# Two chained transformer blocks: zeros, norm columns, a bias table and the last gate/up columns handled differently

### What is the reference?

```python
q = rms_norm(q.reshape(B, S, H_MOBA, HEAD_DIM), q_g)
k = rms_norm(k.reshape(B, S, H_MOBA, HEAD_DIM), k_g)
...
mod = jax.nn.silu(c) @ w_ada + b_ada
h = rms_norm(x, norm_g) * (1 + scale) + shift
```

```python
gate, up = jnp.split(x @ w_gu, 2, axis=-1)
return (jax.nn.silu(gate) * up) @ w_down
```

### What does the change do?

Zeros from ScalarE, norm rows, an earlier table, merged columns.

1. **Zeros.** `turn_heads` takes two scale columns instead of zeroed tiles: ScalarE writes all 128 partitions of both halves, each with a column that is nonzero in 64 partitions only (`head_rows`, or the halves of `gp`). GpSimd's `zeros` goes.
2. **Norm rows.** The heads' norm weights are loaded as rows by ScalarE's queue (one load for each name, twice the 64 values side by side) and turned with the others; `columns` and `cg` go. VectorE makes `gp` with six small operations. Only the first two thirds of `b_ada` are loaded as rows, in two loads.
3. **Constants.** The ones leave `cst` and are written by GpSimd; `cst` is loaded by ScalarE's queue behind the last copy of the turned x, ahead of product "z". The head rows come as a small load from the same array.
4. **Blocks of products at the start.** `keep_busy(n)` issues n float32 products of 128 x 256 whose results nobody reads: five behind the first pair of row sums, three behind the turns of x.
5. **Bias table.** Its 16 loads move to the feed-forward before the mixer, in pairs, each behind the evacuation of one of the first eight products. `nab` and `G` move to the end of the mixer's memory.
6. **Merged columns.** The last 256 gate columns and the last 256 up columns make one product of 512; its slabs are loaded in two halves. ScalarE and VectorE evacuate gate and up from one bank.

```diff
+    for r in range(2):
+        c[r, C_ROWS + 64 * r:C_ROWS + 64 * r + 64] = 1.0
...
-        def gemm(g, x, k0, key, src, n0, n, by, head=1, tail=1, between=None, mid=None, roll=0, soon=None):
+        def gemm(g, x, k0, key, src, n0, n, by, head=1, tail=1, between=None, mid=None, roll=0, soon=None,
+                 two_sides=False):
...
+            if two_sides:
+                wv = src.rearrange("(c p) (g f) -> p c g f", p=128, g=2)
+                wide = slice(n0, n0 + n // 2)
...
-            w.wait_ge(*at("cst"))
+            w.wait_ge(*at("ones"))
...
+        def keep_busy(n):
+
+            w.wait_ge(*at("x"))
+            for _ in range(n):
+                mm(banks[0][:, 0:256], ident, h[:, 0, 0:256], True, True)
...
         turn_row(0, 0)
         turn_row(0, 1)
+        keep_busy(5)
         list(rows_of_ada(0, 2))
...
                 to_xt(("x", l), lambda c, t: xn[:, t, c * 128:c * 128 + 128], 8, lambda c, t: [("xn", l, t)], by="xh")
+                keep_busy(3)
                 turn_row(0, 2)
...
-            for j in range(6):
-                n = 512 if j < 5 else 256
+            for j in range(5):
...
+            gemm((s, "up", 5), XT, 0, key, wg, 2560, 512, "evd", two_sides=True)
+            turn_hid(4)
             side.add((turn_hid(5) for _ in range(1)), 1)
...
-                if zeros:
-                    w.wait_ge(*at("zeros", *zeros))
-                    ac_(upper_half(dst[:, j:j + m, :]), from_[0:64], scale=scale if scale == 1.0 else scale[0:64])
-                    ac_(lower_half(dst[:, j:j + m, :]), from_[64:128],
-                        scale=scale if scale == 1.0 else scale[64:128]).then_inc(*up("qk", s, j))
+                if sides:
+                    w.wait_ge(*at("cols"))
+                    ac_(dst[:, j:j + m, 0:256], from_, scale=sides[0])
+                    ac_(dst[:, j:j + m, 256:512], from_, scale=sides[1]).then_inc(*up("qk", s, j))
...
-        e.dma_start(cst[:, 128:], d["consts"][:, 128:C_OH]).then_inc(*landed("cst"))
...
+        e.dma_start(rows[r0:r0 + 2, :], d["consts"][0:2, C_ROWS:C_END]).then_inc(*landed("rows"))
+        for name in ("moba_q_g", "moba_k_g", "mla_q_g", "mla_k_g"):
+            r0, a = row_of[name], d[name]
+            e.dma_start(rows[r0:r0 + NL, :].rearrange("l (r n) -> l r n", r=2),
+                        bass.AP(tensor=a.tensor, offset=0, ap=[[a.shape[1], NL], [0, 2], [1, 64]])).then_inc(
+                *landed("rows"))
...
+            if l == 0:
+                e.dma_start(cst[:, 128:], d["consts"][:, 128:C_OH]).then_inc(*landed("cst"))
...
+            def ev_last(g, t, ps):
+                ev_gate((s, "gate", 5), t, ps[:, 0:256])
+                ev_up(g, t, ps[:, 256:512])
...
-                    w.wait_ge(*at("cg"))
-                    tt(gp[:, :], cg[:, 0:8:2], cg[:, 1:8:2], ALU.mult).then_inc(*up("gp"))
+                    w.wait_ge(*at("cols"))
+                    w.wait_ge(*at("gpone"))
+                    for r in range(NL):
+                        for z in range(2):
+                            stt(gp[:, 3 * r + z:3 * r + z + 1], col("moba_q_g", r), col("moba_k_g", r), head_rows[z],
+                                ALU.mult, ALU.mult)
+                        m_ = tt(gp[0:64, 3 * r + 2:3 * r + 3], col("mla_q_g", r)[0:64], col("mla_k_g", r)[0:64], ALU.mult)
+                    m_.then_inc(*up("gp"))
...
+        e.memset(ones[:, :], 1.0).then_inc(*up("ones"))
...
-                columns()
-            if l:
-                w.wait_ge(*at("sc", "mla", 0, NU - 1))
-            zeros(ktz, "moba", l)
...
+        def bias_table(s, l):
+
+            f_ = d["na_rpb_2"][l]
+            for hh in range(8):
+                w.wait_ge(*at("evd", (s, "up" if hh % 2 else "gate", hh // 2), 1))
+                for r in range(2):
+                    dst = G[64 * r:64 * r + 64, :, :].rearrange("p (h u) w -> p h u w", u=6)
+                    e.dma_start(dst[:, hh], bass.AP(
+                        tensor=f_.tensor, offset=f_.offset + (5 - r) * 31 - 48 + 465 * hh,
+                        ap=[[1, 64], [31, 6], [1, 64]])).then_inc(*landed("G", l))
...
+            if len(src.shape) == 4:
+                sides = chunk_view(raw[c % NRAW], c).rearrange("p k (g f) -> p k g f", g=2)
+                for g in range(2):
+                    e.dma_start(sides[:, :, g, :], src[:, :, g, :]).then_inc(*landed(f"raw{c % NRAW}", c))
+                continue
```

More of the change, by code:

```diff
@@ L270, in build @@
     cst = sb("cst", [128, C_OH])
+    ones = sb("ones", [128, 128])
     rows = sb("rows", [128, 128])
@@ L374, in stat @@
         return st[:, stat_of[name]:stat_of[name] + n]
+    head_rows = [col("head_rows", r) for r in range(2)]
     ident = cst[:, C_ID:C_ID + 128]
@@ L730, in pe @@
                 w.wait_ge(*at("acc", l, 4, 7))
[L731 removed]
+                mm(o, ones[:, :], acc_of[l, 4][:, j2 * 512:j2 * 512 + 512], True, True).then_inc(*up("turn", l, 4 + j2))
             side.drain()
@@ L957, in to_xt_rows, with turn_heads @@
                             scale=cscale(c + j)).then_inc(*up("xh", s, t, c + j))
-        def turn_heads(s, nblk, dst, width, old=None, scale=1.0, zeros=None):
+        def turn_heads(s, nblk, dst, width, old=None, scale=1.0, sides=None):
             for j in range(0, nblk, 2):
@@ L1174, in act @@
             w.wait_ge(*at("gp"))
-            turn_heads(("mobak", l), 4, ktz, 128, scale=gp[:, 2 * l:2 * l + 1], zeros=("moba", l))
+            turn_heads(("mobak", l), 4, ktz, 128, sides=[gp[:, 3 * l + z:3 * l + z + 1] for z in range(2)])
             side.add(attention("moba", l), NU + 3)
@@ L1297, in turn_hid @@
                 to_xt((s, "hid", j), 4 if j < 5 else 2, BIG, 4 * j)
-            for j in range(6):
-                n = 512 if j < 5 else 256
+            def ev_last(g, t, ps):
+                v = temp(("evd", (s, "gate", 5), t))
+                w.wait_ge(*at("mm", g, t))
+                ac_(v[:, 0:256], ps[:, 0:256], ACT.Tanh, scale=keep[:, 2 + t:3 + t]).then_inc(
+                    *up("tanh", (s, "gate", 5), t))
+            for j in range(5):
                 if j == 0:
-                    gemm((s, "gate", j), XT, 8, n, ev_gate, head=STAG, between=between)
+                    gemm((s, "gate", j), XT, 8, 512, ev_gate, head=STAG, between=between)
                 else:
-                    gemm((s, "gate", j), XT, 8, n, ev_gate)
-                gemm((s, "up", j), XT, 8, n, nothing)
+                    gemm((s, "gate", j), XT, 8, 512, ev_gate)
+                gemm((s, "up", j), XT, 8, 512, nothing)
                 if j:
                     turn_hid(j - 1)
+            gemm((s, "up", 5), XT, 8, 512, ev_last)
+            turn_hid(4)
             side.add((turn_hid(5) for _ in range(1)), 1)
@@ L2351, in vectors @@
                     *landed("bc"))
-        def zeros(v, *key):
-            e.memset(v[:, :, :], 0.0).then_inc(*up("zeros", *key))
-        def columns():
-            e.memset(cg[:, :], 1.0).then_inc(*up("cgone"))
-            w.wait_ge(*at("cgone"))
-            for l in range(NL):
-                for j, nm in enumerate(("moba_q_g", "moba_k_g", "mla_q_g", "mla_k_g")):
-                    a = d[nm]
-                    for r in range(2 if j < 2 else 1):
-                        e.dma_start(cg[64 * r:64 * r + 64, 4 * l + j:4 * l + j + 1],
-                                    bass.AP(tensor=a.tensor, offset=l * a.shape[1], ap=[[1, 64], [1, 1]])).then_inc(
-                            *landed("cg"))
+        e.memset(ones[:, :], 1.0).then_inc(*up("ones"))
         e.memset(cols[:, 126:128], -0.5).then_inc(*up("half"))
+        e.memset(gp[:, :], 1.0).then_inc(*up("gpone"))
         e.dma_start(relb[:, :], d["rel_bias"]).then_inc(*landed("rel"))
```

86 lines of the change are left out of this document (44 added, 42 removed).

### Where does the old version spend its time?

The page is one execution under the profiler, slowest core; times in us unless marked ns, Lnnn a source line. Parts: engine busy times, 40 slices in busy tenths (PEclk is TensorE's granted clock), DMA queues, the critical chain, the costliest instruction groups (busy, mean ns, idle before and its releaser), DMA issues.

```text
span 1629.8 us, 21547 instructions
## 1 busy us (share of the span) xinstructions
PE 1569.5 (96%) x7668; PEld 1292.3 (79%) x7668; DVE 1050.8 (64%) x1742; ACT 870.7 (53%) x1526; POOL 137.7 (8%) x163
## 2 busy tenths in 40 slices
PE   3989999999999999999999999999999999999998
PEld 3867787788887787877788887888778887778886
DVE  6977877666556456686765547565646568675553
ACT  2666567554445556564644446444555656454442
POOL 0520021000000300022000000000120002100000
PEclk9999999999999999999999999999999999999999
DMA  9974573365555724646555555655583454665652
GB/s 346 300 243 156 167 244 129 106 205 178 184 193 166 197 90 136 181 136 207 192 184 179 191 184 182 199 175 181 168 219 118 123 164 139 207 201 173 202 178 73
DMA packets 149191, 293.25 MB, mean 180 GB/s; under 512 B 10214, under 2 KB 23316, under 8 KB 149084
## 3 DMA queue, kind: packets, MB, share of 16 engines
q1 hardware_dynamic: 143168, 276.60, 52.6%
q0 software_dynamic: 4800, 12.29, 3.3%
q10 hardware_dynamic: 1116, 2.99, 0.5%
HBM read 290.77 MB, written 1.06 MB: 179 GB/s over the span
## 4 chain that ended last, share of the span: by engine, by line
PE 83%; DVE 6%; DMA 4%; ACT 3%; POOL 2%; issue 2%; SPq 0%; DVEq 0%; POOLq 0%; ACTq 0%
PE pb L463 78%; PE pb L467 4%; DMA raw<-in_w_in 3%; DVE wl L1457 1%; POOL st L2334 1%; DMA raw<-in_w_ada 1%; ACT wh L870 1%; DVE xt_l L1454 1%; ACT pb L870 1%; DVE mkv L1454 1%; DVE h L1454 0%; POOL cg L2365 0%; POOL bc L2350 0%; DMA bias_scratch<-mk 0%; ACT xt_h L870 0%
## 5 line engine op out<-in xcount | busy, mean ns | idle before, releaser
L870 ACT ACTIVATE wh<-raw 128x1024 fp32r<-128x1024 f32 (+1 forms) x484 | 505.9, 1051 | 435.5 <-PE pb L463 398.1
L1457 DVE TENSOR_TENSOR wl<-raw,wh 128x1024 fp32r<-128x1024 f32 (+1 forms) x484 | 582.0, 1219 | 210.0 <-ACT wh L870 206.1
L463 PE MATMUL pb<-wh,xt_h 128*128 128x512 f32 (+2 forms) x1536 | 593.7, 387 | 6.1 <-ACT xt_h L870 3.3
L463 PE MATMUL pb<-wh,xt_l 128*128 128x512 f32 (+2 forms) x1536 | 585.3, 381 | 2.6 <-DVE xt_l L1454 1.7
L463 PE MATMUL pb<-wl,xt_h 128*128 128x512 f32 (+2 forms) x1536 | 581.8, 379 | 0.0
L463 PEld LDWEIGHTS pb<-wh,xt_l 128*128 128x128 f32 x1536 | 290.2, 189 | 65.1 <-DVE xt_l L1454 10.2
L463 PEld LDWEIGHTS pb<-wh,xt_h 128*128 128x128 f32 x1536 | 290.3, 189 | 61.8 <-issue 10.1
L463 PEld LDWEIGHTS pb<-wl,xt_h 128*128 128x128 f32 x1536 | 290.3, 189 | 52.4 <-issue 2.2
L2334 POOL TENSOR_TENSOR st<-st,cols 128x1 f32<-128x1 f32 (+2 forms) x56 | 58.6, 1053 | 1084.3 <-DVE st L1454 836.6
L463 PE MATMUL pb<-wh,big_h 128*128 128x512 f32 x352 | 138.7, 394 | 0.0
L463 PE MATMUL pb<-wl,big_h 128*128 128x512 f32 x352 | 138.6, 394 | 0.0
(11 more groups left out here) (227 smaller groups left out, 1497.9 us busy)
## 6 DMA issues: line engine op xcount, KB each, us to landing
raw<-in_ffn_w_gu SPq DMA_DIRECT2D x176, 512.0 KB, 4.5
raw<-in_w_in SPq DMA_DIRECT2D x148, 512.0 KB, 4.2
raw<-in_ffn_w_down SPq DMA_DIRECT2D x88, 512.0 KB, 3.9
raw<-in_w_ada SPq DMA_DIRECT2D x48, 512.0 KB, 5.3
raw<-in_w_out SPq DMA_DIRECT2D x32, 512.0 KB, 4.0
raw<-in_w_branch SPq DMA_DIRECT2D x24, 512.0 KB, 3.5
raw<-in_w_in SPq DMA_DIRECT2D x8, 416.0 KB, 4.8
G<-in_na_rpb POOLq DMA_DIRECT2D x32, 96.0 KB, 9.4
```

Of the source, the lines that this page charges most:

```text
L463: return e.matmul(o, a, b, start=start, stop=stop)
L870: return e.activation(o, a, func, **kw)
L1457: return e.tensor_tensor(o, a, b, op)
```

### What were the times without the change?

| what | value |
|---|---|
| median of three runs | 1633.79 us |
| the profiled execution | 1631.56 us |
| its span, first to last instruction | 1629.8 us |
| TensorE busy | 1569.5 us, 96% |
| VectorE, ScalarE, GpSimd busy | 1050.8, 870.7, 137.7 us |
| moved by DMA | 293.25 MB, mean 180 GB/s |
| mean granted clock of TensorE | 0.994 |

### What happened to the run time?

Change in run time: -0.96%.

The changed kernel takes 1616.76 us (median of four runs, 1615.78 to 1617.44), beside it the kernel before 1632.43 (1630.35 to 1634.36). The ratio is 0.9904 with a 95% interval of 0.9887 to 0.9921: faster by 15.7 us, where 13.5 were forecast. The profiled execution took 1615.78 us, 15.8 less than that of before. So the sum nearly holds. Not all of its terms do, and most of what follows is about that.

A forecast was written before the change was run, and what follows sets the result against it. TensorE, busy 1569.5 of 1629.8 us, was taken as the bound, leaving some 60 us of waits or cheaper products. Start 1.0, moba 3.7, mixers 6.3 and merged columns 2.5 made 13.5 won: forecast 1619 us, range 1610 to 1627.

The forecast's parts named there:

- Mixers: Mixers' starts: moving the bias table's loads away removes waits before the turns and a half-clock stretch; 6.3 us won.
- rival two: Mixers' starts: the stall stays because weights fill the queue by themselves; 7.2 us won in total, 1625, chance 0.11.
- a copy in turn: Mixers' starts: a wait left between the turns and their copies, put at 0.2 us in each layer.
- the half clock behind layer 0's stall: Layer 0's mixer start: the slow-clock stretch goes with its stall, 1.2 us won.
- third rival: Whole kernel: full clock from the start, no moba or mixer stalls left; 19.7 us won, 1613, chance 0.10.
- The bias table in the feed-forward: First feed-forward stage: taking in the table's loads in pairs costs 0 us, since DMA has 0.42 free.
- Rival five: First feed-forward stage: the table's pairs hold up the weights; at 1.5 us a pair 24 lost, 1643, chance 0.06.
- Merged columns: Feed-forward stages: 48 products of 512 columns replace 96 of 256; 0.62 us in each of four, 2.5 won.
- Rival four: Feed-forward slabs loaded in halves come late through SP's extra issues; 8.3 us lost, 1627, chance 0.03.
- Start: First stretch: constants leave the first 40 us, 2.0 us, less 1.0 for bytes coming back; 1.0 won.
- Zeros and norm rows: Moba heads' turns: GpSimd's lighter work shortens the waits by 3.0 us, plus half-clock savings; 3.7 won.
- rival one: Moba turns: the stall stays, broadcasts choking the last 256 KB load; moba 0, start 0, 8.8 won, 1623.5, chance 0.16.

The follow-up runs named there:

- e3: Changed kernel with the bias table's 16 loads back at the start of the mixer: 1626.99 us, ratio 0.9965 to the kernel before.
- e4: Changed kernel without the two blocks of five and three products at the start: 1618.04 us, ratio 0.9906 to the kernel before.
- e9: Changed kernel with the load of the constants back in its early place, before the first weight splits: 1618.05 us, ratio 0.9914 to the kernel before.
- e1: Changed kernel with the store of small values `st` back at 896 columns from 912: 1619.11 us, ratio 0.9915 to the kernel before.
- e12: Changed kernel with the store of small values `st` at 904 columns instead of 912: 1624.74 us, ratio 0.9952 to the kernel before.
- e2: Kernel before the change, with only its store `st` enlarged from 896 to 912 columns: 1627.57 us, ratio 0.9966 to the unedited kernel before.
- e5: Changed kernel with VectorE's addition of the relative bias (`mbias`) moved behind the scaling of k: 1616.94 us, ratio 0.9898 to the kernel before.
- e6: Changed kernel with ScalarE splitting two slabs ahead instead of four during layer 0's product vb: 1617.98 us, ratio 0.9904 to the kernel before.
- e8: Changed kernel run again without edits, on the second chip: 1617.23 us, ratio 0.9900 to the kernel before.
- e10: Changed kernel with GpSimd's ten broadcast loads moved behind the powers for k and the moba turns: 1621.36 us, ratio 0.9929 to the kernel before.
- e7: Changed kernel with both `mbias` behind the scaling of k and ScalarE splitting fewer slabs ahead during vb: 1617.11 us, ratio 0.9903 to the kernel before.

### Why was the prediction right, and where it was not?

1619 was forecast and 1616.76 measured, and of the cases named the forecast is the nearest. By its own steps:

**Mixers, 6.3 forecast: right, and too small.** The first scores come 5.25 and 1.90 us sooner, and 0.3 us more are won in the rest of the two stages, 7.4 together. The mechanism is the one given, as e3 shows; rival two (the table doesn't matter) falls. What was mis-sized are the two ends of the term: nothing was left of the 0.2 us that I kept for a copy in turn, and the half clock behind layer 0's stall cost more than the 1.2 that I took, since 5.25 less the wait of 3.63 is 1.6. (The upper bound of 7.2 doesn't follow from the parts that the prediction names; they make 6.7, the figure that its third rival uses.)

**The bias table in the feed-forward, 0 forecast: right.** Rival five's mechanism is there, without its price. The DMA issues of the changed kernel from 300 to 510 us:

```profile
raw<-in_ffn_w_gu SPq DMA_DIRECT2D x39, 512.0 KB, 8.2
...
raw<-in_ffn_w_gu SPq DMA_DIRECT2D x8, 256.0 KB, 6.5
G<-in_na_rpb POOLq DMA_DIRECT2D x16, 96.0 KB, 7.5
```

Before, the same slabs landed after 4.5 us. They take 8.2 beside the table, and TensorE stands still for 0.41 us in 185, as before: the lead of several slabs is worth more than 3.7 us.

**Merged columns, 2.5 forecast: right.** 11.52 us became 10.90 in the chain, 0.62 in each stage, and the turns and the first slab of the down product covered the longer evacuation. Rival four falls. The Trainium skill, "DMA: Bandwidth & Descriptors", section "Measured", asks for transfers of 1 MiB and more, and by an estimate from it the halves would have cost 9.6 us. The trace doesn't agree here: in the second feed-forward stage of layer 0 the halves landed after 3.6 us each, where the whole slabs of before took 4.4, and TensorE waited for none. The section's figures are for transfers issued from GpSimd; these slabs were issued by SyncE and several ahead. Which of the two makes the difference was not tried.

**Start, 1.0 forecast: too small for z, and perhaps nothing for the end.** z starts 1.78 us sooner, nearly the whole 2.0 that the bytes of the constants were worth. The blocks of products were taken at 0 and are worth 0 (e4); the five took 4.61 us, between the 3.0 and the 6.0 of the prediction, and the three 1.46. (The lower bound, 5.2 lost, can't be redone: its parts, 0.2 for the bytes, 4 for the blocks and 2.6 for the loads, make 6.8.) That I charged 1.0 of the 2.0 for the bytes coming back has the right reason, but whether z's lead lasts beyond the moba turns could not be shown (e9).

**Zeros and norm rows, 3.7 forecast: the step that failed.** I took "1.87 + 1.26, rounded to 3.0", "as VectorE's row is the nearer". The profile after has a gain of 2.07 us between z and the resumption, and the second profile of the same program has 0.2: 87.88 - 33.51 is 54.37, where before it was 54.54. In the six executions that have the changed order here (these two, e1, e3, e4 and e12) this stretch takes 52.47 to 54.51 us. And e2, which has the old order of work with the column loads and the zeros still on GpSimd, took 52.03, less than any of them. So these profiles show no gain in this place. The column loads and the zeros did leave GpSimd, and its powers are no longer what VectorE waits for. That had been a bound only where ScalarE came early, as in e2, whose rows are (ScalarE, then TensorE)

```profile
85.94 1.08 ACT L870 ACTIVATE qt<-pb 128x512 f32<-128x512 f32 x2
...
87.30 0.98 PE L467 MATMUL pb<-cst,qkv 128*128 128x128 f32 x7 [1.22 <-DVE qkv L1457]
```

with the product at 88.04, behind VectorE and 2.10 us behind the start of the copies. In the profile before, and in all six executions of the changed order, ScalarE set the end, which waits for weights ahead of copies that the turns need. The row for it, 7.16 us, stood in the prediction as the lower bound and as rival one, with 0.16. Its mechanism is what e5, e6, e8 and e10 show. Its other half, that the start gives nothing either, stays open: the product resumed at 85.94 to 88.31 us in the six executions, at 88.04 and 89.79 in the two of the old order. The Trainium skill, "TensorE: Matmul & The Clock Gate", section "Architectural detail: the array is 16× 32×32, not 1× 128×128", calls the queues of ScalarE and VectorE strictly first in, first out; the trace agrees: the turned q was complete by 81 us in both profiles, and its copies started at 84.5 and 86.5, behind waits for the weights of later products.

**What was not in the sum: 2.1 us from the place of the tiles.** I read the 16 columns of `st` as room for values. They are worth nearly as much as the merging, 2.1 for 2.5.

So the sum came out 2 us short with a term too large and three too small, and that it came so near is in part luck: what was overcharged in the first block was made up by the mixers' 1.1 and by the 2.1 of the tiles' place, which no step of the prediction had. The first block is the least certain part of it even now: the first turn of the feed-forward stood at 326.76 and 330.02 us in two profiles of the changed kernel, at 326.99 to 330.99 in e1, e3, e4 and e12, and at 330.59 in the one before and 328.51 in e2, which has the old order of work. The lead of 3.83 us in the table above is one execution's. With the other profile it is 0.6. What can be counted on are the 12 us behind that turn; the medians leave some 4 us for the first block, and no profile says where in it they are won.

### What carries over to other kernels?

Where several engines are late at the same place, the one whose wait the profile names last in one execution may not be the bound in the next: compare two profiles of the same program, and look for the quantity that keeps a fixed distance to the end (here the copies of `qt`, 1.41 to 1.42 us in every execution that they bound). In a stretch where the DMA engines stand at 0.9 and more, count the bytes that must land by the end of it and move bytes out of the stretch to where the engines are idle, as the bias table was; here, moving work between engines inside it only moved the wait (e5 to e7). After any change of the sizes of tiles, compare the pace of products that were not touched, and try the allocation a few columns higher or lower.

### What the hardware did that I had not expected

The pace of these products depends on where their 32-bit stationary tile lies in memory: twelve of 512 columns took 2.72 us in one place, 2.747 with the tile 64 bytes lower and 2.80 with it 32 bytes lower, at the same granted clock of 1.00. The first two paces were seen in both programs, the last in the changed one: there 252 products take 58.80 us instead of 57.19.

Stretches at half clock are not a property of the kernel alone: between 90 and 130 us one execution of the changed kernel had full clock throughout and another a mean of 0.90, in runs whose medians are 1616.76 and 1617.23 us. In e10 it fell to a mean of 0.83 there, behind the scores' waits of 3.83 and 2.79 us. A few us that a profile shows in the first 300 us of this kernel are therefore no evidence without a second profile.
